# Attention on one Trainium2 core: the value products of two tiles move behind the scores of the next odd step

## The chip, the cores and the metric

The kernel runs on one core of a Trainium2 chip (trn2). The metric is the device time of one execution in microseconds, the median of several runs. One more execution was recorded by the hardware profiler; the rows below are from it.

## What is computed

One inference step of a two-layer decoder for a prompt of 1024 tokens and for 8 samples with one token each. Layer 0 is a matrix memory and a pooling mixer with an MLP, layer 1 is multi-head latent attention with an MLP. The change lies in the attention of the prompt, 8 heads over 1024 positions:

```python
def mla_attend(q_lat, q_pe, keys_c, keys_pe, q_pos, k_pos):
    s = (jnp.einsum('bthr,bsr->bhts', q_lat, keys_c) + jnp.einsum('bthd,bsd->bhts', q_pe, keys_pe)) * MLA_SCALE
    s = jnp.where(k_pos[None, :] <= q_pos[:, None], s, -jnp.inf)
    pr = jax.nn.softmax(s, axis=-1)
    return jnp.einsum('bhts,bsr->bthr', pr, keys_c)
```

The kernel does this with the heads' own keys and values (projected up first), so that the value product gives the head's 128 output channels.

## The kernel before, in words

The program is written by hand, one instruction stream for each engine, with counted semaphores between them. Every engine takes its instructions in the order in which they are written. No scheduler moves anything.

The prompt's attention runs over four pairs of heads. A pair (lines 2076 to 2180 on TensorE) first projects queries, keys and values, and then goes through 16 tiles of 128 queries: tile m belongs to head m // 8 of the pair and to query block t = m % 8, and it has t + 1 blocks of keys. Tile by tile the work is:

- TensorE, `scores(m)` (lines 2129 to 2141, S(m) in the prediction): five products per stretch of up to 512 keys, into one of two halves of four PSUM banks, by m % 2. It waits until the exponentials of tile m - 2 have been taken from that half.
- VectorE, `maxima(m)` (lines 1614 to 1623): adds the causal mask to the diagonal block (line 1620), takes the row maximum (line 1622).
- ScalarE, `exps(m)` (line 1110): exponentials with their sum.
- VectorE, `normalise(m)` (lines 1625 to 1632): reciprocal (line 1629) and product with it (line 1631).
- TensorE, `transposes(m)` (lines 2143 to 2151, T(m)): t + 1 transposes of the normalised tile in groups of up to four, into banks 4 and 5. It waits for `normalise(m)`.
- ScalarE, `copies(m)` (line 1118): the transposed tile to SBUF.
- TensorE, `values(c)` (lines 2153 to 2162, V(c)): the value products of the two tiles 2c and 2c + 1 in one accumulation, into bank 6 or 7. It waits for the copies of tile 2c + 1 and for `output(c - 2)`.
- VectorE, `output(c)` (lines 1634 to 1638): copies the result to SBUF. It waits for `values(c)`.

TensorE issues S(0) and S(1), and then at each step m: S(m + 2), T(m) and, at even steps from 2 on, V(m/2 - 1). At step 15 of the first three pairs two rope products of the next pair (`rope_queries`, line 509) stand ahead of T(15), and a third behind it; V(7) comes last. VectorE's order is:

```python
                maxima(0)
                for m in range(16):
                    if m + 1 < 16:
                        maxima(m + 1)
                    normalise(m)
                    if m >= 3 and m % 2:
                        output((m - 3) // 2)
                output(NPT - 1)
```

The first pair is written out on all engines, the later ones stand in loops (on TensorE the last one is written out too). After the fourth pair all engines meet at a barrier (`phase_end`).

Of the kernel before, what the change touches and what calls it, by code (L numbers as in the profile page):

```python
# [128 lines left out]
def build(nc, a, o):  # L129
    with ExitStack() as ctx:  # L130
# [5 lines left out]
        def sem(name):  # L136
            if name not in sems:
                sems[name] = ctx.enter_context(nc.semaphore(name))
            return sems[name]
# [200 lines left out]
        def wait(eng, name, value):  # L340

            if not isinstance(value, int) or value > 0:
                eng.wait_ge(sem(name), value)
# [4 lines left out]
        def blk(b):  # L348
            return slice(b * TB, (b + 1) * TB)
# [156 lines left out]
        def product(pe, out, weights, rhs):  # L506

            for k, w in enumerate(weights):
                mm = pe.matmul(out, w, rhs(k), start=(k == 0), stop=(k == len(weights) - 1))  # L509
            return mm  # L510
# [1272 lines left out]
        def _(pe):  # L1783
# [39 lines left out]
            for v in range(NB * (OUT0 - IN0)):  # L1823
                m, b = divmod(v, NB)
# [220 lines left out]
            for v in range(NB * 7):  # L2045
                m, b = divmod(v, NB)
# [25 lines left out]
            def rope_queries(b):  # L2072
                product(pe, bank[b][:, 0:TB], [wq_pair[:, k, 2 * P:] for k in range(4)], lambda k: cq[:, k, blk(b)])\
                    .then_inc(sem("pj_mm"), 1)

            def pair(i, first, last):
# [52 lines left out]
                def scores(m):  # L2129
                    h, t = divmod(m, NPT)  # L2130
                    wait(pe, "att_e", i * 16 + (m - 1))
                    at, L = m % 2 * 1024, (t + 1) * P
                    for c in range(0, L, 512):
                        e = min(L, c + 512)
                        out, q = psum[:, at + c:at + e], slice(t * P, (t + 1) * P)
                        pe.matmul(out, qh[h][:, q], kh[h][:, c:e], start=True, stop=False)  # L2136
                        pe.matmul(out, qh[h][:, q], khl[h][:, c:e], start=False, stop=False)
                        pe.matmul(out, qhl[h][:, q], kh[h][:, c:e], start=False, stop=False)
                        pe.matmul(out, qrope[h][:, q], krope[:, c:e], start=False, stop=False)  # L2139
                        mm = pe.matmul(out, qrope[h][:, q], krope_low[:, c:e], start=False, stop=True)  # L2140
                    mm.then_inc(sem("att_s"), 1)

                def transposes(m):
                    pe.wait_ge(sem("att_p"), i * 16 + (m + 1))
                    for g, (first, count) in enumerate(GROUPS[m % NPT]):
                        gi = GBASE[m] + g
                        wait(pe, "att_pt", i * GPAIR + (gi - 1))
                        for k in range(count):
                            mm = pe.transpose(bank[4 + gi % 2][:, k * P:(k + 1) * P],  # L2149
                                              pr[m % 2][:, (first + k) * P:(first + k + 1) * P], ident)  # L2150
                        mm.then_inc(sem("att_tg"), 1)

                def values(c):
                    t = 2 * c % NPT
                    wait(pe, "att_o", i * NPT + (c - 1))
                    pe.wait_ge(sem("att_pt"), i * GPAIR + GBASE[2 * c + 2])
                    v = Vp[:, :, 2 * c // NPT * P:(2 * c // NPT + 1) * P]
                    for k in range(t + 1):
                        pe.matmul(bank[6 + c % 2][:, 0:2 * P], v[:, k, :], PT[c % 2][:, k, :, :].rearrange("p a t -> p (a t)"),  # L2159
                                  start=(k == 0), stop=False)  # L2160
                    pe.matmul(bank[6 + c % 2][:, P:2 * P], v[:, t + 1, :], PT[c % 2][:, t + 1, 1, :], start=False, stop=True)\
                        .then_inc(sem("att_pv"), 1)
# [3 lines left out]
                for m in range(16):  # L2166
                    if m + 2 < 16:
                        scores(m + 2)
                    if m == 15 and not last:
                        pe.wait_ge(sem("att_w"), i * 96 + 192)  # L2170
                        pe.wait_ge(sem("att_e"), i * 16 + 15)
                        for b in range(2):
                            rope_queries(b)
                    transposes(m)
                    if m >= 2 and m % 2 == 0:
                        values(m // 2 - 1)
                if not last:
                    pe.wait_ge(sem("att_e"), i * 16 + 16)
                    rope_queries(2)
# [3 lines left out]
            for b in range(NB):  # L2183
                rope_queries(b)
            pair(0, True, False)
            with pe.Fori(1, HA // 2 - 1) as i:
                pair(i, False, False)
            pair(HA // 2 - 1, False, True)
            phase_end(pe, 4)

# [164 lines left out]
```

## Time and profile before

| | |
|---|---|
| median of 3 runs | 2675.53 us (2675.33 to 2681.04) |
| the profiled execution, its own time | 2684.95 us |
| its span in the trace | 2682.8 us |
| TensorE's mean granted clock in it | 0.988 of full speed |
| TensorE busy | 2601.0 us, 97% of the span |
| VectorE, ScalarE, GpSimd busy | 41%, 22%, 30% |
| the chain that ended last | 89% on TensorE, 6% on VectorE |
| the tiles of the four pairs | 1339.2 to 1660.1 us of the span, with the projections between them |

Busy time and span come from the one profiled execution, whose own time lies above the median of the runs. Idle time of an engine counts only where the chain of waits goes through it. In a timeline the idle time before an instruction and what ended it stand in square brackets; equal instructions that follow one another stand in one row, and their number behind the x.

### The profile page before, as it was taken

The numbers are of one execution on the slowest core, as the hardware profiler recorded it, in microseconds if no ns is written. First come the engines' busy times: TensorE is split into PE (matmuls) and PEld (weight loads), VectorE is DVE, ScalarE is ACT, GpSimd is POOL, SyncE is SP. The second block draws the span as 40 slices with busy tenths as digits, with TensorE's granted clock in tenths as the row PEclk, the third lists the DMA queues.
The fourth block names the chain that finished last, engine by engine and source line by source line (L and its number), as shares of the span: only waits on it lengthen the run. The fifth ranks groups of instructions, "written<-read, shape, count | busy, mean of one in ns | idle before, by whom it ended". The sixth has DMA issues, their size and how long they took to land.

```text
span 2682.8 us, 42285 instructions
## 1 busy us (share of the span) xinstructions
PE 2601.0 (97%) x16925; PEld 2433.3 (91%) x16925; DVE 1104.6 (41%) x2047; ACT 588.2 (22%) x1290; POOL 809.5 (30%) x432
## 2 busy tenths in 40 slices
PE   8999789999999999999999998998999999999998
PEld 8999756999999999999677777777999999999998
DVE  4447733422222222254546444556742222222224
ACT  3003521210111011131234334552211001100113
POOL 1006601433333333323000001334453333333330
PEclk9999899999999999999999999998999999999999
DMA  3124300211111111111000003872121111111101
GB/s 98 48 56 149 111 28 24 87 48 44 45 44 47 47 47 47 39 55 28 23 17 21 20 17 135 271 269 66 55 64 48 48 47 47 47 47 47 47 23 63
DMA packets 191168, 168.65 MB, mean 63 GB/s; under 512 B 16036, under 2 KB 180134, under 8 KB 186829
## 3 DMA queue, kind: packets, MB, share of 16 engines
q1 hardware_dynamic: 172926, 115.33, 14.7%
q0 software_dynamic: 7584, 41.98, 4.5%
q10 hardware_dynamic: 10551, 9.83, 1.1%
q8 instruction: 77, 1.26, 0.2%
q14 instruction: 30, 0.25, 0.0%
HBM read 157.97 MB, written 9.36 MB: 62 GB/s over the span
## 4 chain that ended last, share of the span: by engine, by line
PE 89%; DVE 6%; DMA 1%; PEld 1%; ACT 1%; POOL 1%; issue 1%; PEldq 0%; SPq 0%; ACTq 0%; DVEq 0%; POOLq 0%
PE psum L1993 27%; PE psum L2009 26%; PE psum L509 9%; PE psum L1833 7%; PE psum L2033 3%; PE psum L2209 3%; PE psum L2159 2%; PE psum L2299 2%; PE psum L2221 1%; PE psum L2149 1%; PE psum L2244 1%; PE psum L2136 1%; DVE Zr L432 1%; PE psum L2140 1%; PE psum L2139 1%
## 5 line engine op out<-in xcount | busy, mean ns | idle before, releaser
L1509 DVE TENSOR_TENSOR X<-psum,X 128x344 f32<-128x344 f32 x384 | 197.7, 516 | 472.6 <-PE psum L2009 472.6
L1993 PE MATMUL psum<-Gr,Mr 128*128 128x344 f32 x1536 | 366.7, 320 | 0.8 <-DVE Zr L432 0.8
L2009 PE MATMUL psum<-Zr 128*128 128x344 f32 x2304 | 365.9, 320 | 1.2 <-DVE X L1509 1.2
L2009 PE MATMUL psum<-Zr,Mr 128*128 128x344 f32 x2304 | 365.7, 320 | 0.0
L1993 PE MATMUL psum<-Gr,Zr 128*128 128x344 f32 x1536 | 365.4, 320 | 0.0
L2009 PEld LDWEIGHTS psum<-Zr 128*128 128x128 f32 x2304 | 363.4, 188 | 1.5 <-DVE X L1509 1.5
L2009 PEld LDWEIGHTS psum<-Zr,Mr 128*128 128x128 f32 x2304 | 363.5, 188 | 0.0
L1039 ACT ACTIVATE Zr<-M 128x344 fp32r<-128x344 f32 x192 | 94.4, 492 | 1180.1 <-DVE M L1497 1180.1
L782 POOL TENSOR_TENSOR Mr<-W,ones 128x1024 fp32r<-128x1024 f32 x72 | 138.0, 1916 | 577.9 <-PE psum L1993 200.1
L782 POOL TENSOR_TENSOR Zr<-W,ones 128x1024 fp32r<-128x1024 f32 x75 | 143.4, 1912 | 516.7 <-PE psum L2009 232.9
L1993 PEld LDWEIGHTS psum<-Gr,Mr 128*128 128x128 f32 x1536 | 266.0, 188 | 1.4 <-DVE Zr L432 1.1
L1993 PEld LDWEIGHTS psum<-Gr,Zr 128*128 128x128 f32 x1536 | 265.9, 188 | 0.0
L1993 PE MATMUL psum<-Zr 128*128 128x344 f32 x768 | 245.7, 320 | 0.0
L1993 PE MATMUL psum<-Zr,Mr 128*128 128x344 f32 x768 | 245.6, 320 | 0.0
L1833 PE MATMUL psum<-Gr,Wr 128*128 128x344 f32 (+1 forms) x1008 | 241.5, 321 | 2.6 <-DVE Wr L1234 2.4
L1497 DVE SCALAR_TENSOR_TENSOR M<-psum,rstd 128x344 f32<-128x344 f32 x192 | 99.1, 516 | 322.3 <-PE psum L1993 322.1
L509 PE MATMUL psum<-Z,W 128*128 128x344 f32 x768 | 224.3, 453 | 2.4 <-DVE Mr L1588 1.7
L509 PEld LDWEIGHTS psum<-Z,W 128*128 128x128 f32 x768 | 145.1, 190 | 77.4 <-DVE Mr L1588 2.2
L1500 DVE TENSOR_TENSOR Zr<-M,Zr 128x344 fp32r<-128x344 f32 x192 | 125.6, 654 | 181.8 <-ACT M L1040 181.8
L784 POOL TENSOR_TENSOR Zr<-W,Zr 128x1024 fp32r<-128x1024 f32 x75 | 186.3, 2484 | 5.9
L784 POOL TENSOR_TENSOR Mr<-W,Mr 128x1024 fp32r<-128x1024 f32 x72 | 181.7, 2524 | 5.6
L1833 PEld LDWEIGHTS psum<-Gr,Wr 128*128 128x128 f32 (+1 forms) x1008 | 170.4, 183 | 7.3 <-DVE Wr L1234 3.2
(361 smaller groups left out, 3505.3 us busy)
## 6 DMA issues: line engine op xcount, KB each, us to landing
W<-in_w_up SPq DMA_DIRECT2D x64, 512.0 KB, 4.1
W<-in_w_down SPq DMA_DIRECT2D x64, 512.0 KB, 3.5
W<-in_w_in SPq DMA_DIRECT2D x26, 512.0 KB, 4.0
W<-in_w_out SPq DMA_DIRECT2D x20, 512.0 KB, 4.1
Z<-in_x_prompt SPq DMA_DIRECT2D x8, 512.0 KB, 7.0
M<-kq_scratch ACTq DMA_DIRECT2D x8, 512.0 KB, 4.8
out_y_p<-Z SPq DMA_DIRECT2D x8, 512.0 KB
M<-decay_scratch SPq DMA_DIRECT2D x6, 512.0 KB, 3.5
```

Source lines behind the costliest of these rows:

```text
L509: mm = pe.matmul(out, w, rhs(k), start=(k == 0), stop=(k == len(weights) - 1))
L782: pool.tensor_tensor(wh, raw, ones[:, 0:1].to_broadcast([P, D]), ALU.mult).then_inc(sem("mlp_hi"), 1)
L784: pool.tensor_tensor(wl, raw, wh.bitcast(F32), ALU.subtract).then_inc(sem("mlp_split"), 1)
L1039: act.activation(hh[layer][:, m, blk(b)], rt[v % 2], ACT.Square).then_inc(sem("mlp_hh"), 1)
L1497: dve.scalar_tensor_tensor(out=rt[v % 2], in0=bank[v % DBANKS][:, 0:TB], scalar=0.0, in1=rstd[:, blk(b)], op0=ALU.max, op1=ALU.mult).then_ ...
L1500: dve.tensor_tensor(hl[layer][:, m, blk(b)], rs[v % 2], hh[layer][:, m, blk(b)].bitcast(F32), ALU.subtract)\
L1509: dve.tensor_tensor(x[:, m, blk(b)], bank[v % DBANKS][:, 0:TB], x[:, m, blk(b)], ALU.add)\
L1833: mm = pe.matmul(bank[v % DBANKS][0:rows, 0:TB], w[:, k, 0:rows], r[:, k, blk(b)], start=(k == 0 and c == 0), stop=(k == KD - 1 and c == 2))
L1993: mm = pe.matmul(bank[v % DBANKS][:, 0:TB], w[:, k, :], r[:, k, blk(b)], start=(k == 0 and c == 0), stop=(k == KD - 1 and c == 2))
L2009: mm = pe.matmul(bank[v % DBANKS][:, 0:TB], w[:, k, :], r[:, k, blk(b)], start=(k == 0 and c == 0), stop=(k == KH - 1 and c == 2))
L2033: mm = pe.matmul(bank[v % DBANKS][:, 0:TB], w_[:, k, :], r[:, k, blk(b)], start=(k == 0 and c == 0), stop=(k == KD - 1 and c == 2))
L2209: mm = pe.transpose(bank[t % 4][:, k * P:(k + 1) * P], src, ident)
```

## The change

At odd steps from 3 on, V(m // 2 - 1) is issued between S(m + 2) (and, at step 15, the rope products) and T(m). It was issued at the even step before, behind T(m - 1). No other line differs.

```diff
                         for b in range(2):
                             rope_queries(b)
+                    if m >= 3 and m % 2 == 1:
+                        values(m // 2 - 1)
                     transposes(m)
-                    if m >= 2 and m % 2 == 0:
-                        values(m // 2 - 1)
                 if not last:
```

TensorE's order in the pairs of the loop, at steps 6 and 7: line 2149 with x3 is the end of T(6), lines 2159 and 2161 are V(2), lines 2136 to 2140 are S(9), and the last rows are the start of T(7). The second piece of the difference follows the first, with one row of S(9) between them.

```order
 L2149 MATMUL psum<-cst,Z 128x128 x3
-L343 REGISTER_ALU
-L2159 MATMUL psum<-Z 128x256 x5
-L2161 MATMUL psum<-Z 128x128
 L2136 MATMUL psum<-Zr 128x256
 L2137 MATMUL psum<-Mr,Zr 128x256
```

```order
 L2139 MATMUL psum<-Mr,Wr 128x256
 L2140 MATMUL psum<-Zr,Wr 128x256
+L343 REGISTER_ALU
+L2159 MATMUL psum<-Z 128x256 x5
+L2161 MATMUL psum<-Z 128x128
 L343 REGISTER_ALU
 L2149 MATMUL psum<-cst,Z 128x128 x4
```

V(2) moved from ahead of S(9) to behind it, with the register instruction that works out what it waits for.

VectorE's order in the loop around `output(1)`, before and now alike: the normalising of tile 5 (line 1631, 128x768), the copy of V(1) (line 1637), mask and maximum of tile 7 (lines 1620 and 1622), the normalising of tile 6 (128x896).

```order
L1631 TENSOR_SCALAR Z<-Z,M 128x768
L1635 REGISTER_ALU
L1637 ISA
L1637 COPY G<-psum 128x256
L1618 REGISTER_ALU
L1620 TENSOR_TENSOR psum<-psum,cst 128x128
L1622 TENSOR_REDUCE M<-psum 128x1
L1629 RECIPROCAL M<-M 128x1
L1631 TENSOR_SCALAR Z<-Z,M 128x896
```

Nothing moved here: VectorE, ScalarE, GpSimd and SyncE have the same order before and now.

## Rows read from the trace of the kernel before

**Rows 1.** Waits from 1335 to 1665 us: engine, line, waited for: total us, times, longest.

```profile
PE psum L2149 <- DVE Z L1631: 12.9, 10, 1.9
```

**Rows 2.** Timeline of PE, second pair: start us, us, engine, line, operation, tiles, count.

```profile
1441.33 0.71 PE L2149 MATMUL psum<-cst,Z 128*128 128x128 f32 x5
1441.87 1.46 PE L2159 MATMUL psum<-Z 128*128 128x256 f32 x6
1443.17 0.38 PE L2161 MATMUL psum<-Z 128*128 128x128 f32 x2
1443.31 0.48 PE L2136 MATMUL psum<-Zr 128*128 128x512 f32 x1
...
1445.46 0.39 PE L2140 MATMUL psum<-Zr,Mr 128*128 128x512 f32 x1
1445.69 0.82 PE L2149 MATMUL psum<-cst,Z 128*128 128x128 f32 x6
...
1448.37 0.98 PE L2149 MATMUL psum<-cst,Z 128*128 128x128 f32 x7 [1.36 <-DVE Z L1631]
...
1451.35 0.38 PE L2161 MATMUL psum<-Z 128*128 128x128 f32 x2
...
1453.92 0.27 PE L2149 MATMUL psum<-cst,Z 128*128 128x128 f32 x1
...
1460.32 0.54 PE L2149 MATMUL psum<-cst,Z 128*128 128x128 f32 x3
...
1465.59 0.71 PE L2149 MATMUL psum<-cst,Z 128*128 128x128 f32 x5
...
1472.66 0.98 PE L2149 MATMUL psum<-cst,Z 128*128 128x128 f32 x7 [1.86 <-DVE Z L1631]
```

**Rows 3.** Timeline of VectorE (DVE), second pair.

```profile
1440.45 0.55 DVE L1631 TENSOR_SCALAR Z<-Z,M 128x640 f32<-128x640 f32 x1
...
1443.71 0.42 DVE L1637 COPY G<-psum 128x256 f32 x1
1445.89 0.30 DVE L1620 TENSOR_TENSOR psum<-psum,cst 128x128 f32<-128x128 f32 x1 [1.75 <-PE psum L2140]
...
1447.55 0.69 DVE L1631 TENSOR_SCALAR Z<-Z,M 128x896 f32<-128x896 f32 x1
1448.16 0.29 DVE L1620 TENSOR_TENSOR psum<-psum,cst 128x128 f32<-128x128 f32 x1
...
1451.88 0.42 DVE L1637 COPY G<-psum 128x256 f32 x1 [2.20 <-PE psum L2161]
...
1453.23 0.29 DVE L1631 TENSOR_SCALAR Z<-Z,M 128x128 f32<-128x128 f32 x1
...
1459.77 0.42 DVE L1631 TENSOR_SCALAR Z<-Z,M 128x384 f32<-128x384 f32 x1
...
1464.71 0.55 DVE L1631 TENSOR_SCALAR Z<-Z,M 128x640 f32<-128x640 f32 x1
```

**Rows 4.** Timeline of ScalarE (ACT), second pair: end of the exponentials of tile 9.

```profile
1454.13 0.21 ACT L1110 ACTIVATION_READ_ACCUMULATOR Z<-psum,M 128x1 f32 x1
```

**Rows 5.** Timeline, first pair: end of V(2) on PE, its copy on VectorE.

```profile
1362.33 0.39 PE L2161 MATMUL psum<-Z 128*128 128x128 f32 x2
...
1362.75 0.42 DVE L1637 COPY G<-psum 128x256 f32<-128x256 f32 x1 [2.03 <-PE psum L2161]
```

**Rows 6.** Stretches (busy PE, PEld, DVE, ACT, POOL, then PEclk); timeline of PE later on.

```profile
1472.00:1474.00 2.00, 1.33 (x10) 1.29 (x11) 1.45 (x3) 1.55 (x4) 0.00 (x0) 1.00 0.00 0
1864.00:1866.00 2.00, 2.00 (x8) 2.00 (x8) 0.68 (x3) 0.00 (x0) 0.00 (x0) 0.50 0.06 18
...
1830.82 5.99 PE L2299 MATMUL psum<-Zr,Mr 128*128 128x344 f32 x24 [4.00 <-DVE Zr L1706]
...
1837.42 22.89 PE L2299 MATMUL psum<-Zr,Mr 128*128 128x344 f32 x144
1863.27 0.47 PE L2273 MATMUL psum<-cst,M 64*128 64x64 f32 x2 [2.95 <-DVE M L1743]
```

## Prediction, made blind

> **What bounds the kernel now.** I read the page first: the chain that ended last lies on TensorE (PE) for nearly its whole length, so only what leaves PE idle, or slows it, can move the time. Next I listed who waited for whom over the attention of the four head pairs. There PE's one repeated loss is its transposes (line 2149) waiting for VectorE's normalising (line 1631) [rows 1]. The timeline of the second pair shows where: before T(6) PE idles 1.36 us and before T(14) 1.86 us, and at no other transposes of a full step [rows 2]. (S, T and V are the scores, transposes and value products; T(6) are the transposes of tile 6.)
>
> VectorE's timeline tells why [rows 3]. S(7) ends at 1445.46 + 0.39 = 1445.85; the mask of tile 7 starts at 1445.89, the maximum follows, and only then comes the normalising of tile 6, at 1447.55 for 0.69 us, to 1448.24. T(6) starts 0.13 us later. So a chain runs from the end of S(7) over VectorE to T(6), and PE has too little to put into it. The reader should see a second thing: VectorE's copy of a value product (line 1637) stands **between** the normalising of tile 5 (before the copy at 1443.71) and the mask of tile 7 (1445.89). VectorE takes its instructions in that order and waits at the copy if the product is late: it did for 2.20 us before 1451.88 [rows 3].
>
> **What the change does, part by part.** No instruction is added or removed on any engine, no transfer moves, and ACT, VectorE, POOL and SP keep their order. On PE, V(c) goes from behind T(2c+2) to behind S(2c+5): seven products in each of four pairs. V(7) stays last. At step 15 of the first three pairs V(6) now follows two rope products (line 509); what runs there is the same set, PE is busy throughout, and T(15) and V(7) come last as before, so I count 0. If that cover went, only the wait for tile 15's copies before V(7) could show.
>
> *The gain that is on offer.* S(7) no longer waits for V(1), so it starts 1443.31 - 1441.87 = 1.44 us earlier [rows 2], and V(1) goes into the chain that PE waits on. If VectorE followed, the 1.36 us before T(6) would go, and 1.44 of the 1.86 us before T(14).
>
> *Why VectorE does not follow.* The copy of V(1) still stands ahead of the mask of tile 7, and V(1) now ends after S(7). Count from the moment at which T(4) lets PE go on. Before: V(1) takes 1.44, S(7) ends 2.54 after its start (1445.85 - 1443.31), the mask starts 0.04 later: 4.02 us. After: S(7) hands over to the next instruction after 1445.69 - 1443.31 = 2.38; V(1) ends 1.68 after its start (1443.17 + 0.38 - 1441.87); the copy starts 0.15 after that end, as the waiting copy at 1451.88 did after V(2)'s end at 1451.35 + 0.38 = 1451.73 [rows 2, 3]; and the mask starts 0.34 to 0.42 after the copy. The 0.42 is the copy's own duration; the 0.34 is that less the 0.08 by which a mask may overlap the instruction ahead of it (the mask at 1448.16 starts 0.08 before the normalising ends at 1448.24). I take 0.34, because nothing else holds that mask. Sum 4.55. VectorE is therefore **0.53 us later**, not 1.44 earlier: its wait for the scores becomes a longer wait for the product.
>
> *What that costs, step by step* (second pair). A lag of 0.53 reaches PE less the slack of that step. Slack is the start of the transposes, less the end of their normalising, less the 0.13 that T(6) shows from end to start [rows 2, 3]:
> - T(4): 1441.33 - 1441.00 - 0.13 = 0.20, so PE loses 0.33.
> - T(6): no slack, 0.53.
> - T(8): 1453.92 - 1453.52 - 0.13 = 0.27, so 0.26.
> - S(11) now follows T(8) directly, where V(3) stood between them. It needs the exponentials of tile 9, which end at 1454.34 [rows 4], moved by 0.33 + 0.53 to 1455.20; with 0.05 for the release (the mask of tile 7 took 0.04) 1455.25. PE is there at 1453.92 + 1.12 + 0.10 = 1455.14: 0.11.
> - T(10): 1460.32 - 1460.19 - 0.13 = 0, so 0.53.
> - T(12): 1465.59 - 1465.26 - 0.13 = 0.20, so 0.33.
> - T(14): no slack, 0.53.
>
> That is 2.62 us in a pair. In the first pair VectorE's code stands outside the loop, and its waiting copy starts at 1362.75, 0.03 after V(2)'s end at 1362.33 + 0.39 [rows 5]; the lag is 0.12 smaller at six places, 2.62 - 0.72 = 1.90. Sum: 3 x 2.62 + 1.90 = **9.8 us**. Behind the attention stands a barrier of all engines, and its transfers start after it, so nothing there hides the loss.
>
> *The clock.* The gap before T(14) grows from 1.86 to 2.39 us. Rows bound what TensorE's clock does then. Behind the 1.86 us it was granted 1.00 (2.4 GHz); behind a gap of 2.95 us it was granted 0.50 (1.2 GHz) [rows 6]. The new gap lies midway, so I take a fall at two of the four T(14). The price: 144 matmuls of line 2299 take 22.89 us, so 24 take 3.8; the 24 behind a gap of 4.00 us took 5.99 [rows 6], 2.2 us more. A fall costs between 0 (it ends before the gap does) and this; I take 2.2, as PE has dense work behind T(14) like there: **4.4 us**. The Trainium skill, "TensorE: Matmul & The Clock Gate", section "HAM oscillation — how this bites in real kernels", ties a fall to idle gaps that are longer than the new one; by it the 4.4 us would be left out. The fall behind 2.95 us, in a gap that is too short by that rule as well, speaks against it, so the row decides.
>
> **Sum.** 9.8 + 4.4 = 14.2 us. The profiled execution took 2684.95 us (span 2682.8), 9.4 above the median of the runs, 2675.53; on its own scale the sum gives 2699.2, on that of the runs **2689.7 us**. About 0.2%, 5.4 us, is what a measurement of this kernel can tell from no change.
>
> **The rivals.**
> - *The lag alone.* PE's clock stays at 2.4 GHz behind 2.39 us of idle, as behind 1.86: 2675.5 + 9.8 = 2685.3 us. By the rule of the page named above this is what happens. 25%.
> - *A fall at every T(14).* 9.8 + 8.8 = 18.6: 2694.1 us. For it: the gaps are alike in the pairs. 13%.
> - *The slack takes more than I count,* so that only the two places without any, T(6) and T(14), pay, each with the smaller lag 0.41: 8 x 0.41 = 3.3, 2678.8 us, inside 0.2%. For it: the ends of matmuls in the trace are modelled, so 0.1 us here or there is uncertain. Against it: T(10) has no slack either. 9%.
> - *Faster.* The products fill the gaps. It is decided at VectorE's copy: if V(1) is over when VectorE has finished tile 5, the mask follows S(7) at once and PE gains 1.36 + 1.44 = 2.80 a pair, 11.2 in four: 2664.3 us. But the copy stood ready at 1443.71, and V(1) would end at 1441.87 + 2.38 + 1.68 = 1445.93, 2.2 us after that. It needs VectorE over 2 us later than the rows show it. 6%.
> - That the change does not do what it says is excluded by the order of PE's instructions.
>
> **How the numbers follow.** One to three falls with the lag is the likeliest, 47%: 2689.7 us, its own span 2687 to 2692. The range goes down past the lag alone, at the smaller lag in all pairs 4 x 1.90 = 7.6 or 2683.1, to 2681 for the scatter of the runs, and up to 2694, the fall at every T(14). Slower by over 0.2%: 47 + 25 + 13 = 85%; within 0.2%: 9%; faster: 6%.
>
> **What would show it.** In the new trace VectorE's idle time before line 1637, ended by line 2161, should appear in every odd step from 3 on (V(1)'s copy waiting over 2 us), and the idle time before the mask of the same step should be gone. PE's idle before T(6) should read about 1.9 and before T(14) 2.3 to 2.4, with small new waits before T(4), T(10) and T(12). The granted clock behind T(14) should read 0.50 in some pairs. The prediction is wrong if the copy does not wait, if the gaps before T(6) and T(14) shrink, or if the mask starts at the end of the scores.

## The result

The changed kernel takes 2694.12 us, median of 8 runs (2688.54 to 2698.62). The kernel before, over 8 runs, takes 2681.39 us (2675.33 to 2682.72). The ratio is 1.006, 95% interval 1.0045 to 1.0075, so the change costs 16 us (12 to 20). I had forecast 14.2 us and 2689.7 us, with 2681 to 2694 as the range. The direction held and the size came near (the two medians lie 12.7 us apart), but the time lies 0.12 us above the range. Most of that comes from the base: the sum was set on 2675.53 us, the median of only three runs, and the range had no scatter on its upper side. The clock's part was too small as well.

The profiled execution took 2698.6 us, span 2696.6 us. The list of waits over the attention of the changed kernel (engine, line, waited for: total us, times, longest):

```profile
DVE G L1637 <- PE psum L2161: 110.1, 32, 8.5
...
PE psum L2149 <- DVE Z L1631: 17.1, 14, 2.3
```

PE's wait for the normalising has grown from 12.9 us in 10 places [rows 1] to 17.1 us in 14. VectorE now waits at every one of its 32 copies; in the kernel before it waited at 16:

```profile
DVE G L1637 <- PE psum L2161: 62.3, 16, 10.6
```

The timeline of PE in the second pair, at the places of [rows 2]:

```profile
1443.43 0.76 PE L2149 MATMUL psum<-cst,Z 128*128 128x128 f32 x5
...
1447.62 0.38 PE L2161 MATMUL psum<-Z 128*128 128x128 f32 x2
...
1450.98 0.98 PE L2149 MATMUL psum<-cst,Z 128*128 128x128 f32 x7 [1.81 <-DVE Z L1631]
...
1456.69 0.32 PE L2149 MATMUL psum<-cst,Z 128*128 128x128 f32 x1
...
1463.82 0.54 PE L2149 MATMUL psum<-cst,Z 128*128 128x128 f32 x3 [0.25 <-DVE Z L1631]
...
1469.33 0.76 PE L2149 MATMUL psum<-cst,Z 128*128 128x128 f32 x5
...
1476.88 1.75 PE L2149 MATMUL psum<-cst,Z 128*128 128x128 f32 x7 [2.30 <-DVE Z L1631]
1478.42 5.74 PE L509 MATMUL psum<-Z,W 128*128 128x344 f32 x16
```

The gap before T(6) went from 1.36 to 1.81 us, the one before T(14) from 1.86 to 2.30 us. VectorE in the same pair shows why, at the places of [rows 3]:

```profile
1444.91 0.62 DVE L1631 TENSOR_SCALAR Z<-Z,M 128x768 f32<-128x768 f32 x1
1448.17 0.42 DVE L1637 COPY G<-psum 128x256 f32 x1 [2.63 <-PE psum L2161]
1448.51 0.29 DVE L1620 TENSOR_TENSOR psum<-psum,cst 128x128 f32<-128x128 f32 x1
...
1450.16 0.69 DVE L1631 TENSOR_SCALAR Z<-Z,M 128x896 f32<-128x896 f32 x1
```

V(1) ends at 1447.62 + 0.38 = 1448.00. The copy that waited for it starts 0.17 later, the mask 0.34 after the copy. This mask no longer waits for its scores at all; it waits behind the copy.

The second thing is the clock. Stretches of the changed kernel behind its longer gaps (us, busy time of PE, PEld, DVE, ACT, POOL, then PEclk as a share of full speed):

```profile
1384.00:1388.00 4.00, 4.00 (x14) 2.60 (x13) 0.92 (x2) 1.13 (x4) 0.00 (x0) 0.59 0.02 4
1477.00:1480.00 3.00, 3.00 (x10) 2.42 (x11) 0.92 (x2) 1.25 (x4) 0.00 (x0) 0.50 0.00 0
1546.00:1548.00 2.00, 2.00 (x6) 1.55 (x6) 0.00 (x0) 0.15 (x2) 0.00 (x0) 0.50 0.00 0
1573.00:1575.00 2.00, 2.00 (x5) 1.29 (x4) 0.00 (x0) 0.35 (x1) 0.00 (x0) 0.50 0.00 0
1665.00:1668.00 3.00, 3.00 (x10) 2.43 (x10) 0.60 (x1) 1.04 (x2) 0.00 (x0) 0.50 1.02 421
```

TensorE ran at its lower level (1.2 GHz) behind T(14) in all four pairs, and in the third pair behind T(6) too (1546). In the profile of the kernel before it had fallen behind none of these eight places, T(6) and T(14) of the four pairs.

The loss lies in the attention. From the first S(0) to the end of the last value product it took 1660.13 - 1339.20 = 320.93 us before and 1674.44 - 1338.06 = 336.38 us now, 15.45 more. The two ends before, then now:

```profile
1339.20 0.47 PE L2136 MATMUL psum<-Zr 128*128 128x128 f32 x1 [1.39 <-DVE Zr L1612]
...
1659.75 0.38 PE L2161 MATMUL psum<-Z 128*128 128x128 f32 x2
```

```profile
1338.06 0.33 PE L2136 MATMUL psum<-Zr 128*128 128x128 f32 x1 [1.39 <-DVE Zr L1612]
...
1674.06 0.38 PE L2161 MATMUL psum<-Z 128*128 128x128 f32 x2
```

### The profile page after: what moved, and what is told of

It reads as the page before. It is cut to its first block, busy times and chain, and to the rows that moved or that the text cites. A ratio compares the mean times of both kernels' runs of the same rounds, so it can differ in the third digit from the quotient of the medians.

```text
span 2696.6 us, 42285 instructions
## 1 busy us (share of the span) xinstructions
PE 2612.5 (97%) x16925; PEld 2439.7 (90%) x16925; DVE 1103.3 (41%) x2047; ACT 588.2 (22%) x1290; POOL 810.1 (30%) x432
## 4 chain that ended last, share of the span: by engine, by line
PE 89%; DVE 6%; issue 1%; DMA 1%; PEld 1%; ACT 1%; POOL 1%; PEldq 0%; ACTq 0%; SPq 0%; DVEq 0%; POOLq 0%
PE psum L1993 27%; PE psum L2009 26%; PE psum L509 9%; PE psum L1833 7%; PE psum L2033 3%; PE psum L2209 3%; PE psum L2159 2%; PE psum L2299 2%; PE psum L2221 1%; PE psum L2149 1%; PE psum L2244 1%; PE psum L2136 1%; DVE Zr L432 1%; POOL M L733 1%; PEld psum L1789 1%
```

## The experiments

All ratios are to the kernel before, with their 95% intervals. My theory: the copy holds VectorE until the product is over (the lag), and the longer gaps bring the clock down (the falls). The rival for most runs: the product's new place costs PE by itself, the same for each of the seven.

**The copy moved out of the way.** The changed kernel, and on VectorE:

```diff
-                    if m >= 3 and m % 2:
-                        output((m - 3) // 2)
+                    if m >= 4 and m % 2 == 0:
+                        output(m // 2 - 2)
+                output(NPT - 2)
                 output(NPT - 1)
```

> The changed kernel, with VectorE's copy of a value product (line 1637) moved behind the normalising of the next even tile, so that it no longer stands ahead of the mask of tile 2c+5. Theory (the copy holds VectorE until the product is over): the mask starts at the end of the scores, the gap before T(6) goes from 1.8 us to under 0.2 and the one before T(14) from 2.3 to about 0.4, the clock no longer falls behind them; 2.8 us in each of four pairs, so about 11 us less than the kernel before, ratio about 0.996. Rival (the products behind the scores cost PE time by themselves, whatever VectorE does): the gaps stay near 1.8 and 2.3 us and the time stays 10 to 16 us above the kernel before, ratio 1.004 to 1.006.

Measured: 2675.42 us, ratio 0.9991 (0.9982 to 0.9999). With the products where the change put them the loss is gone, and the kernel is slightly faster than the one before. The gap before T(6) is gone, and what is left before T(14) waits for something else. PE in the second and third pair of this kernel (its scores stand in line 2137, its transposes in line 2150):

```profile
1445.66 0.98 PE L2150 MATMUL psum<-cst,Z 128*128 128x128 f32 x7
1447.04 0.39 PE L2137 MATMUL psum<-Zr 128*128 128x256 f32 x1 [0.40 <-ACT Z L1110]
...
1452.35 0.50 PE L2137 MATMUL psum<-Zr 128*128 128x512 f32 x1 [0.20 <-ACT Z L1110]
...
1557.00 0.98 PE L2150 MATMUL psum<-cst,Z 128*128 128x128 f32 x7 [0.46 <-ACT Z L1118]
```

So the theory of the cause holds, but my 11 us did not come: 2.4 us came (0.3 to 4.8). One part is shown: ScalarE ends last now, 0.40 us before S(9), 0.20 before S(11) and 0.46 before T(14). From S(0) to the next S(0) a pair without a fall of the clock takes 87.18 us here (third pair) against 89.04 before (second pair): 1.86, not 2.8, or 7.4 us in four pairs. Part of the way from 7.4 us down to 2.4 is the clock: over its 11 runs the mean granted clock is 0.9891, against 0.9907 in the 18 runs of the kernel before that were measured with it. By the slope in the last section (2 us for 0.001) that is some 3 us, an estimate. Where the clock falls instead is open: in its one profile it is low at 1429 to 1433 us, for one, where it was not before.

**The gaps filled.** The changed kernel, with products that nobody reads ahead of T(6) and T(14), into the bank that V(2) and V(6) clear next:

```diff
+                def fill(c, count):
+                    wait(pe, "att_o", i * NPT + (c - 1))
+                    for _ in range(count):
+                        pe.matmul(bank[6 + c % 2][:, 0:512], qh[0][:, 0:P], kh[0][:, 0:512], start=True, stop=True)
...
+                    if m == 6 or m == 14:
+                        fill(m // 2 - 1, 6 if m == 6 else 8)
                     transposes(m)
```

> The changed kernel with idle work put into its two gaps: 6 more score-like products of 512 columns (0.23 us each, 1.4 us) before T(6) and 8 (1.9 us) before T(14), into a bank that the next value product clears. The output stays the same. Theory (lag and falls of the clock, about half each): T(6) and T(14) start no later, their idle time shrinks to about 0.4 us, the granted clock stays at 1.00 behind them, and five falls of 1.7 us go: 8 to 9 us less than the changed kernel, so 6 to 9 us above the kernel before, ratio 1.002 to 1.0035. Rival (the loss is all lag, the clock costs nothing): same time as the changed kernel, ratio about 1.006.

Measured: 2689.27 us, ratio 1.0039 (1.0025 to 1.0052), just above the 1.002 to 1.0035 expected. More work on PE makes the changed kernel faster, by 4.9 us of the medians, 5.6 us of the ratios (1.006 less 1.0039, of 2679 us); the intervals of the two ratios overlap, so the size is uncertain by about as much. The first pair, and the stretch behind T(14) in the second:

```profile
1380.02 2.11 PE L2167 MATMUL psum<-Zr 128*128 128x512 f32 x8
1382.38 0.98 PE L2149 MATMUL psum<-cst,Z 128*128 128x128 f32 x7 [0.25 <-DVE Z L1631]
1383.20 4.79 PE L509 MATMUL psum<-Z,W 128*128 128x344 f32 x16
```

```profile
1474.00:1478.00 4.00, 4.00 (x19) 2.91 (x19) 0.92 (x2) 1.11 (x4) 0.00 (x0) 1.00 0.00 0
```

With the gap at 0.25 us the clock stays at 1.00 and the 16 rope products take 4.79 us. In the changed kernel, first pair:

```profile
1384.59 6.48 PE L509 MATMUL psum<-Z,W 128*128 128x344 f32 x16
```

A fall costs 6.48 - 4.79 = 1.69 us here. The traces agree: without falls behind its gaps the attention takes 1664.69 - 1336.67 = 328.02 us, 8.4 less than in the changed kernel, five falls of 1.67. What remains over the kernel before is mainly the lag: 1.0039 or 10.4 us (6.7 to 13.9) by the runs, 328.02 - 320.93 = 7.1 us by the traces.

**The same filling in the kernel before.** 5 products before T(6), 6 before T(14), with the value products at the even steps.

> The kernel before with idle products of 512 columns in its two gaps, 5 (1.2 us) before T(6) and 6 (1.4 us) before T(14). Theory: the clock did not fall behind these shorter gaps anyway, so nothing is to be had; T(6) and T(14) start when they did, ratio 0.999 to 1.001. Rival (idle products speed up the kernel whatever the gap): as much less than the kernel before as the filled changed kernel is less than the changed one, 0.998.

Measured: 2678.18 us, ratio 0.9999 (0.999 to 1.0009). Filling buys nothing where the clock had not fallen; the gain above was not that of busier products in general.

**Two of the seven.**

```diff
+                    if m == 5 or m == 13:
+                        values(m // 2 - 1)
                     transposes(m)
-                    if m >= 2 and m % 2 == 0:
+                    if m >= 2 and m % 2 == 0 and m not in (4, 12):
                         values(m // 2 - 1)
```

> Of the seven moved products only two move, V(1) and V(5), the ones that feed the chains to T(6) and T(14); the other five stay where they were. Theory: both gaps grow by about 0.5 us, so a lag of 1.06 us in a pair, 4.2 us in all, and the clock falls behind T(14) in most pairs (1.7 us each, 5 to 7 us): 9 to 11 us above the kernel before, ratio 1.0035 to 1.004. Rival (all seven cost alike): two sevenths of 16 us, 4.6 us, ratio 1.0017.

Measured: 2688.37 us, ratio 1.0044 (1.0029 to 1.0058), so 12 us, with the rival's 1.0017 outside. Much of this is the clock: the mean granted clock of its runs is 0.9874, against 0.9907 for the kernel before, 6.6 us by the slope in the last section, an estimate. Second pair, and the stretches behind T(14) in the four pairs:

```profile
1446.55 0.98 PE L2149 MATMUL psum<-cst,Z 128*128 128x128 f32 x7 [1.81 <-DVE Z L1631]
1471.28 1.25 PE L2149 MATMUL psum<-cst,Z 128*128 128x128 f32 x7 [2.30 <-DVE Z L1631]
```

```profile
1383.00:1387.00 4.00, 4.00 (x18) 3.05 (x17) 0.42 (x1) 0.00 (x0) 0.00 (x0) 1.00 0.00 0
1472.00:1475.00 3.00, 3.00 (x10) 2.46 (x9) 0.59 (x1) 1.00 (x2) 0.00 (x0) 0.50 0.00 0
1564.00:1567.00 3.00, 3.00 (x9) 2.37 (x8) 0.19 (x1) 0.62 (x2) 0.00 (x0) 0.50 0.00 0
1655.00:1659.00 4.00, 3.48 (x23) 2.98 (x20) 1.04 (x2) 1.89 (x4) 0.02 (x1) 1.00 0.95 378
```

The gaps before T(14) are those of the changed kernel, 2.12, 2.30, 2.30 and 2.23 us from the first pair to the fourth. There the clock fell behind all four; here it fell behind the two of 2.30 us only.

**The other five.** The complement: V(1) and V(5) stay at steps 4 and 12, the rest moves.

> The complement: V(0), V(2), V(3), V(4) and V(6) move, V(1) and V(5) stay. Theory: small waits before T(4), T(8), S(11), T(10) and T(12), together 1.5 us in a pair, 6 us in all; the gaps before T(6) and T(14) stay at 1.36 and 1.86 us and the clock does not fall behind them: ratio about 1.002. Rival (all seven cost alike): five sevenths of 16 us, 11.4 us, ratio 1.0043.

Measured: 2685.47 us, ratio 1.003 (1.0016 to 1.0043), 8 us. The theory's 1.002 lies inside; the rival's 1.0043 lies at the interval's end, so this run's time does not exclude it. The first experiment does, in which the moved products cost nothing. The trace shows what the five cost:

```profile
1446.90 0.98 PE L2149 MATMUL psum<-cst,Z 128*128 128x128 f32 x7 [1.36 <-DVE Z L1631]
1459.74 0.54 PE L2149 MATMUL psum<-cst,Z 128*128 128x128 f32 x3 [0.25 <-DVE Z L1631]
1472.38 0.98 PE L2149 MATMUL psum<-cst,Z 128*128 128x128 f32 x7 [1.86 <-DVE Z L1631]
```

The two gaps are those of the kernel before, the clock fell behind none of the eight, and what is added are small delays such as the 0.25 us before T(10). So the two products bring the falls, while of the lag the five bring at least half: the attention takes 326.25 us in the trace with the two (two falls, 3.4 us, among them) and 326.75 us in this one, against 320.93 before. By the runs the two parts, 12 and 8 us, add up to more than the 16 of the whole, which their intervals allow.

**The copy's place alone.** The kernel before, with VectorE's order of the first experiment.

> The kernel before, with VectorE's copies (line 1637) moved behind the normalising of the next even tile as in the first experiment, and the products left where they were. Theory: in the kernel before the copy waits for nothing on the chains to T(6) and T(14), so its place is worth nothing there; both gaps stay at 1.4 and 1.9 us, ratio 0.999 to 1.001. Rival (the gain of the first experiment came from the copy's place alone): ratio 0.997 to 0.999, like that experiment.

Measured: 2678.57 us, ratio 1.0002 (0.9992 to 1.0012). The copy's place is worth nothing as long as the product is there when VectorE comes to the copy on these chains.

**The copy twice.** The changed kernel, and in `output(c)`, ahead of the copy (`twice` is a new tile that nothing reads):

```diff
+                    if c < NPT - 1:
+                        dve.tensor_copy(twice[:, :], bank[6 + c % 2][:, 0:2 * P])
```

> The changed kernel with VectorE's copy of the seven moved products done twice (a second copy of the same 256 columns to a place that nothing reads, ahead of the real one; the outputs stay the same). Theory (the copy lies on the chain between the product and T): 0.34 to 0.42 us more at six places of each pair, 8 to 10 us more than the changed kernel, ratio to the kernel before 1.009 to 1.010. Rival (only the product's place counts, the copy is beside the path): as the changed kernel, 1.006.

Measured: 2709.03 us, ratio 1.0107 (1.009 to 1.0124), 13 to 15 us more than the changed kernel where I expected 8 to 10, and the rival's 1.006 is out. VectorE, then PE in the second pair (lines are one to three higher here):

```profile
1449.63 0.42 DVE L1639 COPY twice<-psum 128x256 f32<-128x256 f32 x1 [2.72 <-PE psum L2164]
1449.97 0.41 DVE L1640 COPY G<-psum 128x256 f32 x1
1450.31 0.29 DVE L1621 TENSOR_TENSOR psum<-psum,cst 128x128 f32<-128x128 f32 x1
```

```profile
1452.78 0.98 PE L2152 MATMUL psum<-cst,Z 128*128 128x128 f32 x7 [2.02 <-DVE Z L1632]
...
1479.40 0.98 PE L2152 MATMUL psum<-cst,Z 128*128 128x128 f32 x7 [2.53 <-DVE Z L1632]
```

Each copy puts 0.34 us between the product and the mask, and both gaps grow by over 0.2 us. That chain is only part of the 13 to 15 us. In the traces the attention takes 339.76 us, 3.4 more than in the changed kernel, with four falls at the gaps where that has five, so about 5 us of lag. The rest goes with the clock: its mean over the runs is 0.985, against 0.988 in the changed kernel, some 6 us by the slope in the last section, again an estimate.

**The chain itself cut.** The experiments say that both gaps are the chain from S(7) over the maximum of tile 7 to the normalising of tile 6. That normalising needs nothing of tile 7. The kernel before, with one swap on VectorE:

```diff
-                    if m + 1 < 16:
-                        maxima(m + 1)
-                    normalise(m)
+                    if m in (6, 14):
+                        normalise(m)
+                        maxima(m + 1)
+                    else:
+                        if m + 1 < 16:
+                            maxima(m + 1)
+                        normalise(m)
```

> The kernel before with one swap on VectorE: the normalising of tiles 6 and 14 stands ahead of mask and maximum of tiles 7 and 15. Theory (both gaps are the chain from S(7) over the maximum of tile 7 to the normalising of tile 6, which VectorE could have done while it waited 1.8 us for S(7)): both gaps go, 1.36 + 1.86 = 3.2 us in each of four pairs, 12.9 us less than the kernel before, ratio 0.995. Rival (another wait, ScalarE's copies or exponentials, stands right behind the gap, as 0.4 us of it did in the first experiment): half of that or less, ratio 0.997 to 0.999.

Measured: 2667.68 us, ratio 0.9952 (0.9936 to 0.9968): 12.9 us (8.6 to 17.1) less than the kernel before, and faster than both kernels. VectorE, then PE (transposes in line 2153), second pair:

```profile
1441.44 0.69 DVE L1631 TENSOR_SCALAR Z<-Z,M 128x896 f32<-128x896 f32 x1
1443.02 0.30 DVE L1620 TENSOR_TENSOR psum<-psum,cst 128x128 f32<-128x128 f32 x1 [0.89 <-PE psum L2144]
```

```profile
1444.09 0.98 PE L2153 MATMUL psum<-cst,Z 128*128 128x128 f32 x7
...
1466.98 0.98 PE L2153 MATMUL psum<-cst,Z 128*128 128x128 f32 x7 [0.46 <-ACT Z L1118]
```

The normalising of tile 6 runs in the time in which VectorE waited for S(7), and T(6) starts without a wait. Of the gap before T(14) 0.46 us is left, on ScalarE's copies. In the trace the attention takes 310.25 us, 10.7 less than the 320.93 before, which is close to 3.2 less 0.46 in each of four pairs.

## Why the prediction was right, and where it was wrong

- **The cause was right.** VectorE's copy waits (2.63 us at V(1), where I said over 2), and the mask follows it by 0.34, the value I took. Taking the copy out of the way, doubling it, and moving two or five of the products all moved the waits as this says. Of the small new waits that I had named, the trace lists only the one before T(10); T(4) and T(12) come later without a wait being listed.
- **The lag was nearly the right size, a little too large.** From T(4) to T(14) the second pair grew from 1472.66 - 1441.33 = 31.33 us to 1476.88 - 1443.43 = 33.45, by 2.12; I had 2.62 - 0.33 = 2.29. Piece by piece: to T(6) 0.51 (0.53 expected), to T(8) 0.16 (0.26), to T(10) 0.73 (0.64, S(11) with it), to T(12) 0.24 (0.33), to T(14) 0.48 (0.53). I had 9.8 us in all; the filled kernel shows 7.1 in its trace (8.0 if the fall of 0.95 us that the last section shows is taken out of the kernel before) and 10.4 (6.7 to 13.9) over its runs. V(6) at step 15 costs nothing, as I said: from T(14) to the next S(0) the second pair takes 45.76 us before and 45.75 in the filled kernel.
- **One step that failed is the clock's term, by its count.** I took two falls at 2.2 us, 4.4 us. A fall costs 1.69 us, but in the profile there are five, behind every T(14) and one T(6): 8.4 us. I had put 13% on every T(14), and had not thought of T(6), whose 1.80 us gap in that pair is no longer than the 1.86 behind which the kernel before had kept its clock. The same gaps before T(14) brought four falls in the changed kernel and two when two products move, so their number is a matter of the execution. On average over runs the falls at the gaps cost about what filling saves, 5 to 6 us; the mean granted clock, 0.9881 against 0.9905 in 41 runs of the kernel before, gives about 5 us by the slope in the last section. That 14.2 comes so near the measured 12.7 to 16 us is in part luck: too few falls, each too dear, and a lag a little too large.
- **The other step that failed is the base of the sum, and it moved the time most.** 2675.53 was the median of three runs that went from 2675.33 to 2681.04, and I set the sum on it as if it were sharp. Over 8 runs the same kernel has 2681.39, and over 18 and 23 further runs beside the experiments 2679.28 and 2678.75. So the base lay 3.2 to 5.9 us too low, which is more than the error of the sum, 14.2 against 12.7 between the two medians, or 16 by the ratio. A range with the run-to-run span of the kernel before on its upper side, from 2681.04, would have held the time.
- **The rule of the page that I named** (the Trainium skill, "TensorE: Matmul & The Clock Gate", section "HAM oscillation — how this bites in real kernels") would have left the falls out. The trace disagrees: the granted clock is 0.50 behind gaps of 2.12 to 2.30 us, and one of 1.80.
- **The faster rival fell where I had put its point of decision,** at the copy. With the copy out of the way the kernel is faster than before, but by 2.4 us instead of 11.2.

## What to carry to other kernels

Before moving work on one engine into another engine's wait, look at what the other engine has queued between the two: a copy that had not been late on this chain became the gate of the chain, and the filler lengthened the gap it was to fill. Look first at whether the waiting engine's own chain holds something that could have been done while it waited; here one swap on VectorE took the first gap away and left 0.46 us of the second. And set a forecast on the spread of the runs, not on the median of a few.

## What the runs showed of the hardware

A fall of the clock is not a matter of the gap alone. The kernel with the copy done twice kept its clock behind 2.53 us in its second pair, and the changed kernel lost it behind 2.12 us in its first. The kernel before shows a fall at the first scores of a pair, where PE stops for less than a microsecond at a time, and another kernel with the same order on PE does not. The kernel before, first scores of the third pair, and the same place in the kernel with only the copies moved:

```profile
1521.00:1524.00 3.00, 3.00 (x10) 2.49 (x10) 1.30 (x5) 1.16 (x5) 0.00 (x0) 0.53 0.98 283
```

```profile
1518.00:1522.00 4.00, 3.28 (x20) 2.65 (x19) 2.66 (x10) 1.42 (x6) 0.00 (x0) 1.00 0.85 222
1522.00:1524.00 2.00, 1.83 (x10) 1.37 (x10) 1.70 (x5) 1.64 (x5) 0.00 (x0) 1.00 0.64 212
```

From S(0) to the next S(0) this pair takes 1608.41 - 1518.42 = 89.99 us, 0.95 more than the second pair without a fall, so a fall at this place costs less than the 1.69 us of one ahead of the rope products.

The spread in the runs of one kernel goes with the clock. In the 41 runs of the kernel before that were measured beside the experiments, the 3 with the highest mean granted clock, 0.993, take 2675.2 us on average, and the 3 with the lowest, 0.988, take 2683.0. A straight line through all 41 gives 2.0 us for 0.001 of clock. That fits falls that come in one execution and not in the next, but these runs have no traces, so where the falls lie in them is not shown.
